# Seven of the 31 taps of conv chunk 1 move from TensorE matmuls to VectorE accumulation

## The chip, the cores and the metric

The kernel runs on the eight cores of one Trainium2 chip. Each core computes one element of the batch by the same program, and the cores exchange nothing. The time of a run is the device time of the slowest core, in microseconds. The profile is one further execution of the same program; its rows are those of core 4, the slowest core of that execution.

## The reference

The model is a trunk of four layers on x of shape (8, 2048, 1024), float32. A layer adds three blocks to x, each behind an RMS norm: a mixer block, a squared-ReLU MLP, and a gated embedding. The mixer projects h to 8192 columns and runs four token mixers of 512 channels (A to D), each multiplied by its part of `w_branch`, gated by a sigmoid, summed, and multiplied by `w_out`. The change lies in mixer A:

```python
a, a_gate = jnp.split(a_in, 2, axis=-1)
ya = causal_depthwise_conv(a * jax.nn.sigmoid(a_gate), conf_dw) + conf_dw_b   # 31 taps, 512 channels
ya = jax.nn.silu(layer_norm(ya, conf_ln_g, conf_ln_b))                        # norm over the 512 channels
```

## The kernel before

Everything is held transposed: channels on the 128 partitions, the 2048 tokens along the free dimension, cut into four token tiles of 512 (`tt`). The 512 channels of mixer A are four chunks `c` of 128. Weights come as slabs into a ring of six buffers, by DMAs that POOL issues. PSUM is eight banks of 128x512, handed out in turn.

The order of the work is the order in which the program lists the operations: each engine executes its own operations in that order, and waits on semaphores where an operation depends on one of another engine. Nothing reorders a queue. An operation that waits therefore holds up all that is listed behind it on its engine.

`branch_A` (layer by layer) goes like this.

- **Inputs of the conv.** In two passes `cp` of two chunks each, TensorE projects the gate and the value (line 188), ACT takes the sigmoid (line 275), and DVE multiplies the two into `G[:, c]` in bf16 (line 277).
- **Chunk 0 on DVE.** The conv of chunk 0 is 31 DVE operations over 128x2048: the first multiplies and adds the bias (line 291), and 30 multiply-accumulate in float32 into `ya32[:, 0, :]` (line 294). They are put in a list, and `emit_taps(n)` moves the next n of them into DVE's order: one behind each of the eight products of pass `cp == 1`, then two behind each diagonal build below. 8 + 12 x 2 = 32 places hold all 31.
- **Chunks 1 to 3 on TensorE.** For each chunk, the taps go in four groups of 8, 8, 8 and 7. DVE writes the group's diagonal matrices, one per tap, into one of the two halves of `DG` (line 306: identity times the tap's weights). TensorE then runs, for each token tile, one 128x128 by 128x512 matmul per tap into the chunk's bank for that tile (line 318). The half is `grp % 2`, so a build must wait until TensorE has finished the group that last read that half. A layer has 12 groups and 372 such matmuls.
- **Evictions.** Behind a chunk's last group ACT reads each of its four banks three times: the value to `ya32` (line 326), a bf16 copy to `Tb` (line 330), and the square into `G`, over the chunk's input (line 333).
- **Chunk 0's copies.** When all is emitted, ACT makes the same bf16 copy and square of chunk 0 from `ya32`, for each token tile (lines 339 and 341). They stand in ACT's order behind the 12 evictions of chunk 3.
- **The norm.** `S1(tt)` is eight TensorE matmuls that sum the copies (line 352) and squares (line 354) of the four chunks, in the order of the chunks. `S23(tt)` takes mean and variance from the two banks (ACT lines 359, 363, 365, DVE line 361), then for each chunk subtracts and scales on DVE (lines 369 and 371) and applies SiLU on ACT into `G` (line 373). The order is S1(0), S1(1), S23(0), S1(2), S23(1), S1(3), S23(2), S23(3).

`merge(l, 0)` follows: for each pair of output chunk and token tile, a gate projection (eight matmuls) and a product with the four chunks of `G` (four matmuls), both on line 188. The product of token tile 0 needs S23(0) whole.

Of the kernel before, what the change touches and what calls it, by code (L numbers as in the profile page):

```python
# [9 lines left out]
ALU = mybir.AluOpType  # L10
# [72 lines left out]
def build_program(n_layers, first_layer=0, do_final=True, dbg_steps=None):  # L83
# [56 lines left out]
    def next_bank():  # L140
        b = state["bank"]
        state["bank"] = (b + 1) % 8
        return b
# [115 lines left out]
    def branch_A(l):  # L259
# [6 lines left out]
        for cp in range(2):  # L266
# [14 lines left out]
            if cp == 0:  # L281
                g_rd = [("G", 0, t_) for t_ in range(TT)] + [("Gpad",)]
                y_wr = []
                for t_ in range(TT):
                    y_wr += Mkeys_f(0, t_)

                def mk_tap(k):
                    wk = vcol(l, V_CW + k)
                    src = G[:, 0, GP - 30 + k:GP - 30 + k + S]
                    if k == 0:  # L290
                        return lambda: P.op("dve", lambda e: e.tensor_scalar(
                            out=ya32[:, 0, :], in0=src, scalar1=wk, scalar2=vcol(l, V_CB + 0), op0=ALU.mult, op1=ALU.add),
                            reads=g_rd + [("vecs",)], writes=y_wr)
                    return lambda: P.op("dve", lambda e: e.scalar_tensor_tensor(  # L294
                        out=ya32[:, 0, :], in0=src, scalar=wk, in1=ya32[:, 0, :], op0=ALU.mult, op1=ALU.add),
                        reads=g_rd + [("vecs",)] + y_wr, writes=y_wr)
                for k in range(31):
                    dve_taps.append(mk_tap(k))
        for c in range(1, 4):
            banks = [next_bank() for _ in range(TT)]  # L300
            for grp in range(4):
                half = grp % 2
                taps = list(range(grp * 8, min(grp * 8 + 8, 31)))
                nt = len(taps)
                k0 = taps[0]
                P.op("dve", lambda e, half=half, nt=nt, k0=k0, c=c: e.tensor_tensor(  # L306
# [2 lines left out]
                    in1=vecs[:, l * NV + V_CW + c * 31 + k0:l * NV + V_CW + c * 31 + k0 + nt].unsqueeze(2).broadcast_to([128, nt, 128]),  # L309
                    op=ALU.mult),  # L310
                    reads=[("ident",), ("vecs",)], writes=[("diag", half)])
                emit_taps(2)
                for tt in range(TT):
                    def fn(e, half=half, taps=taps, tt=tt, c=c, banks=banks):
                        ins = None
                        for i, k in enumerate(taps):
                            c0 = GP + tt * TW - 30 + k
                            ins = e.matmul(ps[banks[tt]][:], lhsT=DG[:, half, i, :], rhs=G[:, c, c0:c0 + TW],  # L318
                                           start=(k == 0), stop=(k == 30))
                        return ins  # L320
                    rd = [("diag", half), ("G", c, tt), ("Gpad",)]
                    if tt > 0:
# [2 lines left out]
            for tt in range(TT):  # L325
                P.op("act", lambda e, c=c, tt=tt, b=banks[tt]: e.activation(
                    out=ya32[:, c, ts(tt)], in_=ps[b][:], func=AF.Identity, bias=vcol(l, V_CB + c)),
                    reads=[("ps", banks[tt]), ("vecs",)], writes=Mkeys_f(c, tt))
                oy = (c * 4 + tt) * 1024
                P.op("act", lambda e, c=c, tt=tt, b=banks[tt], oy=oy: e.activation(  # L330
                    out=Tb[:, oy // 2:oy // 2 + TW], in_=ps[b][:], func=AF.Identity, bias=vcol(l, V_CB + c)),
# [1 line left out]
                P.op("act", lambda e, c=c, tt=tt, b=banks[tt]: e.activation(  # L333
                    out=G[:, c, gs(tt)], in_=ps[b][:], func=AF.Square, bias=vcol(l, V_CB + c)),
                    reads=[("ps", banks[tt]), ("vecs",)], writes=[("G", c, tt)])
        emit_taps(31)
        for tt in range(TT):
            oy = (0 * 4 + tt) * 1024
            P.op("act", lambda e, tt=tt, oy=oy: e.activation(out=Tb[:, oy // 2:oy // 2 + TW], in_=ya32[:, 0, ts(tt)], func=AF.Copy),
                 reads=Mkeys_f(0, tt), writes=Tkeys(oy, 1024))  # L340
            P.op("act", lambda e, tt=tt: e.activation(out=G[:, 0, gs(tt)], in_=ya32[:, 0, ts(tt)], func=AF.Square),
                 reads=Mkeys_f(0, tt), writes=[("G", 0, tt)])
        lnb = {}

        def S1(tt):
# [463 lines left out]
```

How the kernel before makes its waits and increments, by code:

```python
    def emit(eng_name, e):  # L708
        waited = {}
        for o in P.ops[eng_name]:
            for d in o.deps:
                sem, val = d.sig
                key = id(sem)
                if waited.get(key, 0) < val:
                    e.wait_ge(sem, val)
                    waited[key] = val
            if o.fn is None:
                continue
            ins = o.fn(e)
            if o.sig is not None:
                if o.dma is not None:
                    ins.then_inc(o.sig[0], 16)
                else:
                    ins.then_inc(o.sig[0], 1)
```

## Time and profile before

| | us |
|---|---|
| median of 3 runs (lowest to highest) | 5601.42 (5601.36 to 5854.81) |
| the profiled execution | 5631.9 |
| its span, core 4 | 5630.3 |
| spans of the other cores | 5593.8 to 5629.3 |
| PE busy | 5274.5 (94%) |
| DVE busy | 2966.7 (53%) |
| ACT busy | 1406.0 (25%) |

The span is the time from the first to the last instruction of a core. In the rows, PE is TensorE's matmuls, DVE is VectorE, ACT is ScalarE. "Idle before" is how long the engine stood still in front of an instruction, and the arrow names whose completion ended the wait.
### The profile page before, as it was taken

The page shows a single profiled execution, that of the slowest core. Times are in us where ns is not written, and L with a number is a line of the kernel's source. Part 1 is how long each engine was busy: PE and PEld are TensorE (multiplying, and loading weights), DVE is VectorE, ACT ScalarE, POOL GpSimd, SP SyncE. Part 2 cuts the span into 40 slices and gives each one's busy share as a digit, 9 for nine tenths or more (in the row PEclk, how much of TensorE's full clock was granted, in tenths as well). Part 3 has the DMA queues.
Part 4 walks back from the last instruction along what each step waited for, and adds up shares of the span by engine and source line. Part 5 has one row for each costly group of instructions (what it writes and reads, how often), then busy time and mean ns, then how long its engine had stood idle before and what let it go on. Part 6 is the DMA issues. An engine that isn't in the chain of part 4 may idle for free.

```text
span 5630.3 us, 72590 instructions; the slowest of 8 cores (5593.8 to 5630.3 us)
## 1 busy us (share of the span) xinstructions
PE 5274.5 (94%) x24100; PEld 2371.4 (42%) x24100; DVE 2966.7 (53%) x4110; ACT 1406.0 (25%) x2289; POOL 289.9 (5%) x342
## 2 busy tenths in 40 slices
PE   6899999999889999999988999999989899999997
PEld 2344544444334454444433445444434344544442
DVE  5515655436752565534674356543478335663447
ACT  2421112112342111212234211222132421122123
POOL 0000000000000000000000000000000000000000
PEclk9889999999889999999988999999999899999997
DMA  5022232332302332333130232233321123233322
GB/s 104 4 27 34 35 40 34 38 38 34 36 4 29 38 37 33 42 38 46 19 36 12 31 38 36 35 37 38 42 29 23 15 31 42 31 38 38 38 34 72
DMA packets 326571, 198.07 MB, mean 35 GB/s; under 512 B 6080, under 2 KB 318400, under 8 KB 325184
## 3 DMA queue, kind: packets, MB, share of 16 engines
q0 software_dynamic: 320032, 175.20, 26.2%
q1 hardware_dynamic: 6176, 18.23, 0.9%
q8 instruction: 204, 3.34, 0.3%
q14 instruction: 159, 1.30, 0.1%
HBM read 360.19 MB, written 8.39 MB: 65 GB/s over the span
## 4 chain that ended last, share of the span: by engine, by line
PE 86%; DVE 7%; ACT 4%; issue 2%; DMA 1%; DVEq 0%; SPq 0%; ACTq 0%
PE ps L188 79%; PE ps L318 6%; DVE hT_sb L247 2%; DVE TF_sb L238 2%; ACT TB_sb L231 1%; PE ps L233 1%; DMA xT_sb<-xT 1%; DVE T_sb L541 1%; DVE small_sb L533 0%; DVE TF_sb L369 0%; DVE TF_sb L371 0%; ACT L373 0%; ACT L363 0%; DVE xT_sb L242 0%; DVE xT_sb L582 0%
## 5 line engine op out<-in xcount | busy, mean ns | idle before, releaser
L188 PE MATMUL ps<-hT_sb,ring_sb 128*128 128x512 bf16 x12800 | 2961.7, 386 | 119.5 <-DVE TF_sb L369 87.9
L188 PEld LDWEIGHTS ps<-hT_sb,ring_sb 128*128 128x128 bf16 x12800 | 1264.6, 99 | 1675.2 <-issue 257.1
L188 PE MATMUL ps<-M_sb,ring_sb 128*128 128x512 bf16 x5120 | 1118.4, 381 | 0.0
L188 PEld LDWEIGHTS ps<-M_sb,ring_sb 128*128 128x128 bf16 x5120 | 502.9, 98 | 607.3 <-issue 10.2
L598 DVE TENSOR_TENSOR M_sb<-ps,TF_sb 128x512 bf16<-128x512 f32 x512 | 353.0, 692 | 506.3 <-ACT TF_sb L596 506.2
L596 ACT ACTIVATE TF_sb<-ps 128x512 f32<-128x512 f32 x512 | 305.8, 597 | 1248.0 <-PE ps L188 1209.1
L623 DVE TENSOR_TENSOR xT_sb<-ps,xT_sb 128x512 f32<-128x512 f32 x512 | 349.9, 691 | 456.6 <-PE ps L188 456.6
L398 ACT ACTIVATE TF_sb<-ps 128x512 f32<-128x512 f32 x512 | 305.3, 597 | 1014.6 <-PE ps L188 949.4
L188 PE MATMUL ps<-G_sb,ring_sb 128*128 128x512 bf16 x2048 | 537.7, 386 | 0.0
L404 DVE TENSOR_TENSOR TF_sb<-ps,TF_sb 128x512 f32<-128x512 f32 x384 | 265.6, 692 | 484.8 <-PE ps L188 470.8
L231 ACT ACTIVATE TB_sb<-xT_sb 128x512 bf16<-128x512 f32 x416 | 240.3, 621 | 464.3 <-PE ps L233 402.9
L318 PE MATMUL ps<-G_sb,diag_sb 128*128 128x512 bf16 x1488 | 329.3, 384 | 17.8 <-DVE diag_sb L306 17.8
L233 PE MATMUL ps<-TB_sb,ones_sb 128*128 128x512 bf16 x416 | 188.4, 480 | 157.4 <-ACT TB_sb L231 145.3
L188 PEld LDWEIGHTS ps<-G_sb,ring_sb 128*128 128x128 bf16 x2048 | 203.7, 99 | 252.9 <-issue 29.9
L406 DVE TENSOR_TENSOR M_sb<-M_sb,TF_sb 128x512 bf16<-128x512 bf16 x384 | 266.1, 693 | 40.6 <-DVE TF_sb L404 0.9
L294 DVE SCALAR_TENSOR_TENSOR M_sb<-G_sb,vecs_sb,M_sb 128x2048 f32<-128x2048 bf16 x120 | 281.6, 2347 | 4.6
L238 DVE RECIPROCAL TF_sb<-TF_sb 128x512 f32<-128x512 f32 x52 | 174.2, 3350 | 180.2 <-ACT TF_sb L236 180.2
L247 DVE SCALAR_TENSOR_TENSOR hT_sb<-xT_sb,vecs_sb,TF_sb 128x512 bf16<-128x512 f32 x384 | 258.7, 746 | 5.4 <-DVE TF_sb L238 0.6
L179 POOL DMA_DIRECT2D ring_sb<-w_in x128 | 112.6, 885 | 2537.5 <-PE ps L188 2497.5
L318 PEld LDWEIGHTS ps<-G_sb,diag_sb 128*128 128x128 bf16 x1488 | 145.5, 98 | 201.6 <-issue 28.5
L401 DVE TENSOR_TENSOR M_sb<-ps,TF_sb 128x512 bf16<-128x512 f32 x128 | 87.9, 691 | 235.4 <-PE ps L188 230.8
L233 PEld LDWEIGHTS ps<-TB_sb,ones_sb 128*128 128x128 bf16 x416 | 41.6, 100 | 301.8 <-issue 296.1
(100 smaller groups left out, 2345.2 us busy)
## 6 DMA issues: line engine op xcount, KB each, us to landing
ring_sb<-w_in POOLq DMA_DIRECT2D x128, 512.0 KB, 9.0
ring_sb<-w_up POOLq DMA_DIRECT2D x64, 512.0 KB, 7.5
ring_sb<-w_down POOLq DMA_DIRECT2D x64, 512.0 KB, 6.8
ring_sb<-w_branch POOLq DMA_DIRECT2D x32, 512.0 KB, 8.4
xT_sb<-xT SPq DMA_DIRECT2D x8, 1024.0 KB, 28.7
ring_sb<-w_out POOLq DMA_DIRECT2D x16, 512.0 KB, 5.9
ring_sb<-w_ple_gate POOLq DMA_DIRECT2D x16, 512.0 KB, 7.6
outT<-xT_sb SPq DMA_DIRECT2D x4, 2048.0 KB, 6.9
```

What stands on the lines that cost most here:

```text
L188: ins = e.matmul(out_ap, lhsT=l, rhs=r, start=(i == 0), stop=(i == n - 1))
L231: P.op("act", lambda e, j=j, tt=tt, tb=tb: e.activation(out=TB[:, tb, :], in_=xT[:, j, ts(tt)], func=AF.Square), reads=[("x", j, tt)], wri ...
L233: P.op("pe", lambda e, j=j, tb=tb, bank=bank: e.matmul(ps[bank][:], lhsT=ones[:], rhs=TB[:, tb, :], start=(j == 0), stop=(j == NJ - 1)), r ...
L238: P.op("dve", lambda e, tf=tf: e.reciprocal(out=TF[:, tf, :], in_=TF[:, tf, :]), reads=[("TF", tf)], writes=[("TF", tf)])
L247: P.op("dve", lambda e, j=j, tt=tt, tf=tf: e.scalar_tensor_tensor(out=hT[:, j, ts(tt)], in0=xT[:, j, ts(tt)], scalar=vcol(l, gcol + j), in ...
L294: return lambda: P.op("dve", lambda e: e.scalar_tensor_tensor(out=ya32[:, 0, :], in0=src, scalar=wk, in1=ya32[:, 0, :], op0=ALU.mult, op1= ...
L318: ins = e.matmul(ps[banks[tt]][:], lhsT=DG[:, half, i, :], rhs=G[:, c, c0:c0 + TW], start=(k == 0), stop=(k == 30))
L398: P.op("act", lambda e, tf=tf, b=bgt: e.activation(out=TF[:, tf, :], in_=ps[b][:], func=AF.Sigmoid), reads=[("ps", bgt)], writes=[("TF", tf)])
L406: P.op("dve", lambda e, tf=tf, j=j, tt=tt: e.tensor_tensor(out=Mb[:, j, ts(tt)], in0=Mb[:, j, ts(tt)], in1=TF[:, tf, :], op=ALU.add), read ...
L596: P.op("act", lambda e, tf=tf, bank=bank: e.activation(out=TF[:, tf, :], in_=ps[bank][:], func=AF.Relu), reads=[("ps", bank)], writes=[("T ...
L598: P.op("dve", lambda e, tf=tf, bank=bank, oc=oc, tt=tt: e.tensor_tensor(out=Mb[:, oc, ts(tt)], in0=ps[bank][:], in1=TF[:, tf, :], op=ALU.m ...
L623: P.op("dve", lambda e, bank=bank, j=j, tt=tt: e.tensor_tensor(out=xT[:, j, ts(tt)], in0=ps[bank][:], in1=xT[:, j, ts(tt)], op=ALU.add), r ...
```

## The change

Chunk 1 keeps only taps 0 to 23 on TensorE, in three groups instead of four; the fourth group (taps 24 to 30) with its diagonal build is gone, and the bank is closed by tap 23. ACT evicts chunk 1 to `ya32` only. The seven other taps are put behind chunk 0's in the list of DVE taps, each a multiply-accumulate over 128x2048 of `ya32[:, 1, :]` from `G[:, 1]`, in the same form as line 294. Three taps instead of two are listed behind each diagonal build. Because `G[:, 1]` is still read by these taps, chunk 1's bf16 copy and square are no longer made from the bank behind chunk 1's conv, but at the end, from `ya32`, in a loop that does chunk 0's four token tiles and then chunk 1's four.

```diff
--- before.py
+++ after.py
@@ -296,11 +296,15 @@
                         reads=g_rd + [("vecs",)] + y_wr, writes=y_wr)
                 for k in range(31):
                     dve_taps.append(mk_tap(k))
+        PE_TAPS1 = 24
         for c in range(1, 4):
             banks = [next_bank() for _ in range(TT)]
+            last_tap = (PE_TAPS1 - 1) if c == 1 else 30
             for grp in range(4):
                 half = grp % 2
-                taps = list(range(grp * 8, min(grp * 8 + 8, 31)))
+                taps = [k for k in range(grp * 8, min(grp * 8 + 8, 31)) if k <= last_tap]
+                if not taps:
+                    continue
                 nt = len(taps)
                 k0 = taps[0]
                 P.op("dve", lambda e, half=half, nt=nt, k0=k0, c=c: e.tensor_tensor(
@@ -309,14 +313,14 @@
                     in1=vecs[:, l * NV + V_CW + c * 31 + k0:l * NV + V_CW + c * 31 + k0 + nt].unsqueeze(2).broadcast_to([128, nt, 128]),
                     op=ALU.mult),
                     reads=[("ident",), ("vecs",)], writes=[("diag", half)])
-                emit_taps(2)
+                emit_taps(3)
                 for tt in range(TT):
-                    def fn(e, half=half, taps=taps, tt=tt, c=c, banks=banks):
+                    def fn(e, half=half, taps=taps, tt=tt, c=c, banks=banks, last_tap=last_tap):
                         ins = None
                         for i, k in enumerate(taps):
                             c0 = GP + tt * TW - 30 + k
                             ins = e.matmul(ps[banks[tt]][:], lhsT=DG[:, half, i, :], rhs=G[:, c, c0:c0 + TW],
-                                           start=(k == 0), stop=(k == 30))
+                                           start=(k == 0), stop=(k == last_tap))
                         return ins
                     rd = [("diag", half), ("G", c, tt), ("Gpad",)]
                     if tt > 0:
@@ -326,6 +330,8 @@
                 P.op("act", lambda e, c=c, tt=tt, b=banks[tt]: e.activation(
                     out=ya32[:, c, ts(tt)], in_=ps[b][:], func=AF.Identity, bias=vcol(l, V_CB + c)),
                     reads=[("ps", banks[tt]), ("vecs",)], writes=Mkeys_f(c, tt))
+                if c == 1:
+                    continue
                 oy = (c * 4 + tt) * 1024
                 P.op("act", lambda e, c=c, tt=tt, b=banks[tt], oy=oy: e.activation(
                     out=Tb[:, oy // 2:oy // 2 + TW], in_=ps[b][:], func=AF.Identity, bias=vcol(l, V_CB + c)),
@@ -333,13 +339,28 @@
                 P.op("act", lambda e, c=c, tt=tt, b=banks[tt]: e.activation(
                     out=G[:, c, gs(tt)], in_=ps[b][:], func=AF.Square, bias=vcol(l, V_CB + c)),
                     reads=[("ps", banks[tt]), ("vecs",)], writes=[("G", c, tt)])
-        emit_taps(31)
-        for tt in range(TT):
-            oy = (0 * 4 + tt) * 1024
-            P.op("act", lambda e, tt=tt, oy=oy: e.activation(out=Tb[:, oy // 2:oy // 2 + TW], in_=ya32[:, 0, ts(tt)], func=AF.Copy),
-                 reads=Mkeys_f(0, tt), writes=Tkeys(oy, 1024))
-            P.op("act", lambda e, tt=tt: e.activation(out=G[:, 0, gs(tt)], in_=ya32[:, 0, ts(tt)], func=AF.Square),
-                 reads=Mkeys_f(0, tt), writes=[("G", 0, tt)])
+            if c == 1:
+                g_rd1 = [("G", 1, t_) for t_ in range(TT)] + [("Gpad",)]
+                y_wr1 = []
+                for t_ in range(TT):
+                    y_wr1 += Mkeys_f(1, t_)
+
+                def mk_tap1(k):
+                    wk = vcol(l, V_CW + 31 + k)
+                    src = G[:, 1, GP - 30 + k:GP - 30 + k + S]
+                    return lambda: P.op("dve", lambda e: e.scalar_tensor_tensor(
+                        out=ya32[:, 1, :], in0=src, scalar=wk, in1=ya32[:, 1, :], op0=ALU.mult, op1=ALU.add),
+                        reads=g_rd1 + [("vecs",)] + y_wr1, writes=y_wr1)
+                for k in range(PE_TAPS1, 31):
+                    dve_taps.append(mk_tap1(k))
+        emit_taps(64)
+        for c01 in (0, 1):
+            for tt in range(TT):
+                oy = (c01 * 4 + tt) * 1024
+                P.op("act", lambda e, tt=tt, oy=oy, c01=c01: e.activation(out=Tb[:, oy // 2:oy // 2 + TW], in_=ya32[:, c01, ts(tt)], func=AF.Copy),
+                     reads=Mkeys_f(c01, tt), writes=Tkeys(oy, 1024))
+                P.op("act", lambda e, tt=tt, c01=c01: e.activation(out=G[:, c01, gs(tt)], in_=ya32[:, c01, ts(tt)], func=AF.Square),
+                     reads=Mkeys_f(c01, tt), writes=[("G", c01, tt)])
         lnb = {}
 
         def S1(tt):
```

## Rows read from the trace of the kernel before

**Rows 1.** The page: busy time by engine, and the chain that ended last.

```profile
PE 5274.5 (94%) x24100; PEld 2371.4 (42%) x24100; DVE 2966.7 (53%) x4110; ACT 1406.0 (25%) x2289; POOL 289.9 (5%) x342
...
PE 86%; DVE 7%; ACT 4%; issue 2%; DMA 1%; DVEq 0%; SPq 0%; ACTq 0%
```

**Rows 2.** Stretches of layer 1: busy us of each engine, granted clock, DMA share, GB/s.

```profile
137.00:208.00 71.00, 71.00 (x329) 31.78 (x328) 55.49 (x30) 19.13 (x29) 0.00 (x0) 1.00 0.00 1
209.00:213.50 4.50, 0.00 (x0) 0.00 (x0) 0.00 (x0) 4.13 (x7) 0.00 (x0) 0.79 0.00 0
214.00:218.50 4.50, 4.50 (x12) 1.47 (x12) 0.60 (x1) 3.73 (x8) 0.00 (x0) 0.50 0.02 4
```

**Rows 3.** Timeline of PE, layer 1: start, us, line, count, idle before and releaser.

```profile
126.71 82.16 PE L318 MATMUL ps<-G_sb,diag_sb 128*128 128x512 bf16 x372 [4.45 <-DVE diag_sb L306]
213.76 0.58 PE L352 MATMUL ps<-T_sb,c_sb 128*128 128x512 bf16 x1 [4.89 <-ACT T_sb L339]
```

**Rows 4.** Timeline of DVE, layer 1's conv; columns as above.

```profile
125.24 1.22 DVE L306 TENSOR_TENSOR diag_sb<-ident_sb,vecs_sb 128x1024 bf16<-128x1024 bf16 x1
126.38 4.80 DVE L294 SCALAR_TENSOR_TENSOR M_sb<-G_sb,vecs_sb,M_sb 128x2048 f32<-128x2048 bf16 x2
131.10 1.22 DVE L306 TENSOR_TENSOR diag_sb<-ident_sb,vecs_sb 128x1024 bf16<-128x1024 bf16 x1
...
149.23 1.23 DVE L306 TENSOR_TENSOR diag_sb<-ident_sb,vecs_sb 128x1024 bf16<-128x1024 bf16 x1 [0.63 <-PE ps L318]
...
162.22 1.23 DVE L306 TENSOR_TENSOR diag_sb<-ident_sb,vecs_sb 128x1024 bf16<-128x1024 bf16 x1 [0.98 <-PE ps L318]
...
195.99 1.09 DVE L306 TENSOR_TENSOR diag_sb<-ident_sb,vecs_sb 128x896 bf16<-128x896 bf16 x1 [0.98 <-PE ps L318]
```

**Rows 5.** Groups by line, layer 2 (1440 to 1720 us): count, busy, mean ns, idle.

```profile
L294 DVE SCALAR_TENSOR_TENSOR M_sb<-G_sb,vecs_sb,M_sb 128x2048 f32<-128x2048 bf16 x30 | 70.4, 2347 | 1.1
...
L306 DVE TENSOR_TENSOR diag_sb<-ident_sb,vecs_sb 128x1024 bf16<-128x1024 bf16 (+1 forms) x12 | 14.3, 1190 | 6.1 <-PE ps L318 5.9
...
L330 ACT ACTIVATE T_sb<-ps,vecs_sb 128x512 bf16<-128x512 f32 x12 | 8.3, 688 | 1.1
...
L339 ACT ACTIVATE T_sb<-M_sb 128x512 bf16<-128x512 f32 x4 | 2.5, 618 | 0.0
```

**Rows 6.** Timeline of ACT, layer 1: first eviction, and the conv's end.

```profile
150.74 0.69 ACT L326 ACTIVATE M_sb<-ps,vecs_sb 128x512 f32<-128x512 f32 x1 [29.50 <-PE ps L318]
...
204.43 0.69 ACT L326 ACTIVATE M_sb<-ps,vecs_sb 128x512 f32<-128x512 f32 x1 [18.17 <-PE ps L318]
...
213.00 0.62 ACT L339 ACTIVATE T_sb<-M_sb 128x512 bf16<-128x512 f32 x1
213.52 0.62 ACT L341 ACTIVATE G_sb<-M_sb 128x512 bf16<-128x512 f32 x1
...
217.16 0.58 ACT L359 ACTIVATE LNR_sb<-ps 128x512 f32<-128x512 f32 x1
```

**Rows 7.** Timeline of PE, layer 1: the first product of the merge.

```profile
226.73 3.57 PE L188 MATMUL ps<-hT_sb,ring_sb 128*128 128x512 bf16 x8 [3.54 <-DVE TF_sb L369]
230.09 1.91 PE L188 MATMUL ps<-G_sb,ring_sb 128*128 128x512 bf16 x4
```

**Rows 8.** Timeline of PE, layer 2: a short wait in a busy stretch.

```profile
1748.13 0.38 PE L425 MATMUL ps<-wsm_sb,ones_sb 128*128 128x512 bf16 x1 [2.27 <-DVE wsm_sb L422]
1748.35 7.07 PE L188 MATMUL ps<-hT_sb,ring_sb 128*128 128x512 bf16 x32
1755.25 0.58 PE L188 MATMUL ps<-T_sb,pws_sb 128*128 128x496 bf16 x2
```

**Rows 9.** Timeline of PE: the conv's matmuls in layers 2 and 4.

```profile
1535.25 82.38 PE L318 MATMUL ps<-G_sb,diag_sb 128*128 128x512 bf16 x372 [4.45 <-DVE diag_sb L306]
...
4293.27 82.38 PE L318 MATMUL ps<-G_sb,diag_sb 128*128 128x512 bf16 x372 [4.45 <-DVE diag_sb L306]
```

## The prediction

> **What bounds the kernel now.** I read the page first. TensorE is busy for 94% of the span and holds 86% of the chain that ended last; VectorE is busy for 53% [rows 1]. That invites moving work from TensorE to VectorE. But these are shares of the whole program, and the change touches some 90 us in each of four layers, so I went to those. The stretches of layer 1 say that in the steady part of the conv (137 to 208 us) TensorE works for all of 71.00 us at granted clock 1.00 (its 2.4 GHz level), and VectorE is already busy for 55.49, or 78% [rows 2]. The timelines give the rest. TensorE's 372 conv matmuls run from 126.71 to 208.87 without a break [rows 3]. VectorE builds a diagonal group in 1.22 us, and a build with its two taps takes 131.10 - 125.24 = 5.86 us [rows 4], against about 6.9 us of TensorE work per group. So TensorE is the bound and VectorE keeps ahead by about one microsecond per group: that is the 0.63 to 0.98 us which it stands idle in front of a build, until TensorE frees the half [rows 4]. The sum of it in a layer is 5.9 us [rows 5]. **5.9 us is all the room there is**, and the change asks for seven taps of 2.347 us [rows 5], 16.4 us.
>
> Behind the conv stands a stretch bound by ACT: 12 evictions from 204.43 to 213.00, eight copies and squares of chunk 0 from 213.00 to 217.16, then the norm's first step, line 359, at once [rows 6]. TensorE waits 4.89 us in it [rows 3].
>
> **The change, part by part** (layer 1; the conv of layers 2 and 4 has the same start and length within 0.3 us [rows 9], and I multiply by four).
>
> *TensorE's saving.* 32 matmuls of this shape follow one another in 1755.25 - 1748.35 = 6.90 us [rows 8], 0.2156 each. 7 taps x 4 token tiles = 28 are removed: 6.04 us. This is worth 6.04 only if TensorE stays the bound.
>
> *VectorE's load.* A tap in a row of taps costs (5.86 - 1.14) / 2 = 2.36 us, the build's 1.14 being 126.38 - 125.24 [rows 4]. With three taps a group takes 5.86 + 2.36 = 8.22 us, against 6.90 on TensorE. VectorE becomes the bound. I follow its builds. The first is at 125.24 as before (pass two still places eight taps), the next ones at 133.46 and 141.68. Here a second wait comes in. Chunk 1 now has three groups, with halves 0, 1, 0, and chunk 2 begins with half 0 again: the double buffer is broken once in each layer. TensorE's third group can start 1.47 us behind its build (126.71 against 125.24 [rows 3, 4]), at 143.15, and ends at 150.05; before, a build followed the end of the matmuls by some 0.2 us (my estimate from counting matmuls up to 149.23 and 162.22 [rows 4]). So chunk 2's first build starts at about 150.25 rather than 141.68 + 8.22 = 149.90: 0.35 lost. Queued behind it on VectorE are all later taps and builds. The remaining seven steps of 8.22, one of them with a 7-tap build (1.09 instead of 1.22 [rows 4]), bring the last build to 207.66. Its matmuls start 1.09 + 0.25 later, at 209.00, and end at 215.04. Before, the conv's last group started at 208.87 - 0.17 - 6.04 = 202.66 (0.17 is what the last matmul runs on, 7.07 - 6.90 [rows 8]). **The conv's end moves out by 6.3 us.** All 31 + 7 = 38 taps are placed by then (8 + 11 x 3 = 41 places), so no tap is left for the end, and the last build is VectorE's last work.
>
> The removed 7-tap build (1.09 us) is in that sum, since there are 10 steps instead of 11. That chunk 1's taps wait for ACT's eviction of chunk 1 costs nothing: they come behind chunk 0's last tap, in the third chunk, more than 30 us after the eviction.
>
> *ACT in the middle.* Chunk 1's eight copies and squares there (0.69 us each [rows 5]) go. ACT stood idle 29.50 us before the first eviction and 18.17 before chunk 3's [rows 6], so this gains nothing.
>
> *ACT at the end.* Eight copies and squares are added. Chunk 0's four pairs take 217.16 - 213.00 = 4.16 us [rows 6], and chunk 1's four pairs stand behind them in ACT's order. S1(0) needs chunk 1's first pair, and line 359 stands behind all of them. S1(0) would begin, wait for chunk 1's square, and then need five matmuls at the slow level (some 0.42 us each; the granted clock in that stage was 0.50, the 1.2 GHz level [rows 2], and eight matmuls behind such a wait start 230.09 - 226.73 = 3.36 us apart in all [rows 7]): it is through some 0.5 us before ACT comes free. So ACT's order decides, and the price is 4.16 us in full. Nothing covers it: the merge's first matmuls already wait for the norm's chain (3.54 us [rows 7]), and the chain keeps its length.
>
> *Clock.* TensorE now stands idle for 8.22 - 6.90 = 1.32 us in front of most groups, and for about 1.65 once. The nearest row is a wait of 2.27 us in a busy stretch: the 32 matmuls behind it ran in 7.07 us, at full level [rows 8]. So I take no loss. The other bound is a drop in front of the last group: eight matmuls then take those 3.36 us where 1.73 would do, 1.6 us more per layer. A drop elsewhere is mostly absorbed, since a group of 6.90 + 1.63 is only 0.3 longer than VectorE's.
>
> *Sum.* 6.3 + 4.16 = 10.5 us per layer, 42 in four. The profiled execution took 5631.9 us, 0.5% above the median; with 42 more it would be 5673.9. On the median of 5601.4 this gives **5643 us, 0.75% slower**.
>
> The Trainium skill, page "TensorE: Matmul & The Clock Gate", section "A second HAM failure mode: psum-queue depth-cycling", speaks against my clock term: there, short TensorE pauses between groups of matmuls made the clock swing between its levels, and throughput suffered. By that rule the sum would be the second rival's; by the row it is the forecast's.
>
> **The rivals.**
>
> 1. *VectorE stays ahead, the saving is real.* For it: VectorE is 53% busy over the span, and a 128x2048 tap could prove cheaper on chunk 1. Against: same form, 30 instances at 2.347 us mean, and 5.9 us of room. Time: -6.04 + 4.16 = -1.9 us a layer, 5594; with ACT's copies hidden too, -24 us, 5577. Chance 0.06.
> 2. *The clock swings.* Every short pause drops TensorE's level. A group then costs 6.90 + 1.63 = 8.53, a little over VectorE's 8.22, so that TensorE is the bound again at a poorer pace: eight full groups x 0.31 and 1.6 in the last give 1.6 to 4.1 us a layer on top, 5650 to 5660. For it: short waits in this kernel are sometimes followed by matmuls at the low level, as behind the 4.45 us in front of the conv, whose 372 matmuls take 82.16 us [rows 3] where 372 x 0.2156 is 80.2. Against: the row of 2.27 us. It is the rule of the Trainium skill named above, whose case no run here shows yet. Chance 0.10.
> 3. *The clock stays low for the whole conv*, the case on the far side. TensorE's 344 matmuls would take 0.42 each, 144 us instead of 82, plus ACT's 4.16: 67 us a layer, 5868, 4.8% slower. It decides if TensorE, 84% busy (6.90 of 8.22), is not held at full level. Against: at the low level a group takes 13.4 us, VectorE is then far ahead, TensorE runs without a pause, and without a pause it came back to full level early in this conv (1.00 from 137 us on [rows 2]). Chance 0.03.
> 4. *The longer conv shows, but ACT's copies do not* (chunk 3's sums turn out to be what S1(0) waits for). Then 6.3 x 4 = 25 us, 5627. Against: line 359 starts the moment ACT's last square is issued [rows 6]. Chance 0.08.
>
> That the change does not do what it says can be left out: the count of places shows where each tap falls.
>
> **How the numbers follow.** The forecast has 0.73. Its own range is 5630 to 5657: the clock bound adds 6, the steps of 8.22 could be 0.1 off each, and executions differ by some. Rivals 2 and 4 lie beside it, so 5620 to 5665 takes in those three and leaves out 1 and 3 with a little of the tails. By 2% (about what a measurement of this kernel tells from no change), faster means below 5489: no case reaches it, 0.01. Slower means above 5713: rival 3 and something unforeseen, 0.04. Within 2%: 0.95.
>
> **What would show it.** In the changed profile: 11 builds per layer with no wait for TensorE except in front of chunk 2's first; three taps between builds; TensorE waiting for line 306 about ten times in each layer, 1.3 us each, where now it waits once; the last conv matmul about 6.3 us later behind the first; 16 copies and squares behind chunk 3's evictions, and line 359 directly after them, 10.5 us later relative to the conv's start. I am wrong if TensorE's conv still runs without a break (rival 1), if its matmuls in the conv follow at 0.42 us (2, 3), or if line 359 comes before ACT's last square.

## The result

| us | before | after |
|---|---|---|
| median of 10 runs (lowest to highest) | 5896.78 (5601.36 to 6617.71) | 5837.42 (5654.91 to 6581.19) |
| undisturbed runs | 5601.4 to 5604.1 | 5654.9 to 5657.2 |
| ratio of undisturbed runs | | 1.0096, 95% interval 1.0080 to 1.0112 |
| profiled execution: slowest core | 5630.3 | 5655.7 |

In half or more of the executions of every kernel some cores ran at a lower granted clock than the others, so the medians compare nothing; the undisturbed runs are those without that, and they alone make this ratio, but not all ratios further down. The change makes the kernel **0.96% slower, some 54 us**; 42 us were forecast.

The page of the changed kernel, busy time and the chain that ended last (compare [rows 1]):

```profile
PE 5237.8 (93%) x23988; PEld 2353.7 (42%) x23988; DVE 3026.1 (54%) x4134; ACT 1401.4 (25%) x2289; POOL 289.2 (5%) x342
...
PE 82%; DVE 9%; ACT 4%; issue 4%; DMA 1%; DVEq 0%; ACTq 0%; SPq 0%
```

The work moved as intended: 112 matmuls fewer, VectorE's busy time up by 59 us. The chain shows what came of it: TensorE's share falls from 86 to 82%, VectorE's rises from 7 to 9% (the chain of before was of another core, and "issue", time in which an engine waits for nothing that the profile shows, is up from 2 to 4%).

Stretches of layer 1 on core 5, the slowest, columns as in [rows 2]: the conv, and the new work of ACT.

```profile
137.00:208.00 71.00, 60.15 (x274) 25.80 (x273) 68.69 (x35) 10.67 (x16) 0.00 (x0) 1.00 0.00 1
222.00:228.50 6.50, 3.45 (x9) 1.11 (x9) 0.00 (x0) 6.50 (x14) 0.00 (x0) 0.50 0.00 0
```

In the conv the two engines have changed places. TensorE was busy for 71.00 of 71.00 us and now is for 60.15; VectorE went from 55.49 to 68.69, 97%. The granted clock stayed 1.00 (2.4 GHz). The second stretch belongs to ACT, at granted clock 0.50 (1.2 GHz).

Timeline of VectorE in layer 1 (compare [rows 4]):

```profile
125.47 1.22 DVE L310 TENSOR_TENSOR diag_sb<-ident_sb,vecs_sb 128x1024 bf16<-128x1024 bf16 x1
126.61 7.26 DVE L294 SCALAR_TENSOR_TENSOR M_sb<-G_sb,vecs_sb,M_sb 128x2048 f32<-128x2048 bf16 x3
133.79 1.22 DVE L310 TENSOR_TENSOR diag_sb<-ident_sb,vecs_sb 128x1024 bf16<-128x1024 bf16 x1
...
142.09 1.22 DVE L310 TENSOR_TENSOR diag_sb<-ident_sb,vecs_sb 128x1024 bf16<-128x1024 bf16 x1
...
150.66 1.23 DVE L310 TENSOR_TENSOR diag_sb<-ident_sb,vecs_sb 128x1024 bf16<-128x1024 bf16 x1 [0.17 <-PE ps L322]
...
208.87 1.08 DVE L310 TENSOR_TENSOR diag_sb<-ident_sb,vecs_sb 128x896 bf16<-128x896 bf16 x1
```

Timeline of TensorE in layer 1 (compare [rows 3]):

```profile
126.94 15.38 PE L322 MATMUL ps<-G_sb,diag_sb 128*128 128x512 bf16 x64 [4.44 <-DVE diag_sb L310]
143.46 7.09 PE L322 MATMUL ps<-G_sb,diag_sb 128*128 128x512 bf16 x32 [1.14 <-DVE diag_sb L310]
152.14 7.09 PE L322 MATMUL ps<-G_sb,diag_sb 128*128 128x512 bf16 x32 [1.59 <-DVE diag_sb L310]
...
185.62 7.09 PE L322 MATMUL ps<-G_sb,diag_sb 128*128 128x512 bf16 x32 [2.20 <-ACT G_sb L339]
...
210.10 6.22 PE L322 MATMUL ps<-G_sb,diag_sb 128*128 128x512 bf16 x28 [1.09 <-DVE diag_sb L310]
...
221.21 0.58 PE L373 MATMUL ps<-T_sb,c_sb 128*128 128x512 bf16 x1 [4.88 <-ACT T_sb L360]
```

The 372 matmuls without a break are broken into groups. A build follows the one before by 8.32 us (125.47 to 133.79) and 8.30 (133.79 to 142.09), and from the third group on TensorE stands idle in front of every group: nine waits of 0.92 to 2.20 us in this layer. The longest comes behind chunk 2's last group, which has only 28 matmuls; the view puts it down to ACT's square of chunk 2, which these matmuls do not read, and their build ended at 185.36, 0.26 us before they start. The conv takes 216.32 - 126.94 = 89.4 us instead of 82.2.

Timeline of ACT behind the conv (compare [rows 6]):

```profile
220.44 0.62 ACT L360 ACTIVATE T_sb<-M_sb 128x512 bf16<-128x512 f32 x1
...
224.60 0.61 ACT L360 ACTIVATE T_sb<-M_sb 128x512 bf16<-128x512 f32 x1
...
228.75 0.57 ACT L380 ACTIVATE LNR_sb<-ps 128x512 f32<-128x512 f32 x1
```

Chunk 0's four pairs take 4.16 us, chunk 1's 4.15, and the norm's first step, now line 380, follows at once.

To add this up I cut each layer, in the traces of both kernels, at four points: first and last conv matmul, first and fourth norm step, next layer's conv (in layer 4 the end). The cores are two near the time of undisturbed runs; each number is a difference of start or end times in the trace. The same four pieces are used throughout:

| layers 1, 2, 3, 4 (us) | before, core 3 (span 5599.9) | after, core 2 (5651.8) |
|---|---|---|
| conv | 82.2, 82.4, 82.4, 82.4 | 89.4, 89.0, 89.4, 89.0 |
| conv's end to the norm | 8.3 each | 12.4, 12.4, 12.7, 12.4 |
| the four norm steps | 33.3 each | 33.3 each |
| the rest | 1254.2, 1255.3, 1254.9, 1213.2 | 1256.9, 1254.9, 1257.9, 1216.4 |

Conv and tail together are 44.3 us longer, close to the 42 of the sum. The last row adds **8.8 us in a place that the change does not touch** (+2.8, -0.4, +3.1, +3.3). The two make 53.0; less the 1.2 by which core 2's first conv starts earlier, that is the difference of the spans, 51.9, to 0.1. On the slowest core, 5, the last row is 11.5 longer (+3.1, +2.2, +3.0, +3.3). The cores differ: its sum is 4972 to 4978 us on the six cores of before other than 4 and 5, and 4977 to 4989 on the eight of the changed kernel, where core 0 has next to no loss.

Where those 8.8 us are, TensorE's timeline behind the wait of [rows 8] shows, in layers 1 and 2 of core 2:

```profile
350.71 0.38 PE L446 MATMUL ps<-wsm_sb,ones_sb 128*128 128x512 bf16 x1 [2.27 <-DVE wsm_sb L443]
350.96 8.75 PE L188 MATMUL ps<-hT_sb,ring_sb 128*128 128x512 bf16 x32
...
1741.15 0.38 PE L446 MATMUL ps<-wsm_sb,ones_sb 128*128 128x512 bf16 x1 [2.27 <-DVE wsm_sb L443]
1741.36 7.07 PE L188 MATMUL ps<-hT_sb,ring_sb 128*128 128x512 bf16 x32
```

and in layer 2 of core 5, of the same execution:

```profile
1743.80 0.38 PE L446 MATMUL ps<-wsm_sb,ones_sb 128*128 128x512 bf16 x1 [2.27 <-DVE wsm_sb L443]
1744.02 8.75 PE L188 MATMUL ps<-hT_sb,ring_sb 128*128 128x512 bf16 x32
```

The same wait of 2.27 us, in one program, is followed by 32 matmuls in 7.07 or in 8.75 us. Core 2 has 8.75 in layers 1, 3 and 4, the layers with the loss, and 7.07 in layer 2, which has none. It is the clock: the first 3.44 us of the two groups on core 2, columns as in [rows 2], have granted clock 0.53 and 1.00.

```profile
350.96:354.40 3.44, 3.44 (x10) 1.32 (x10) 1.40 (x4) 0.00 (x0) 0.00 (x0) 0.53 0.59 39
1741.36:1744.80 3.44, 3.44 (x17) 1.56 (x16) 2.33 (x10) 0.60 (x1) 0.00 (x0) 1.00 0.65 48
```

The first merge gives the remainder, here in layer 1. Before, core 3:

```profile
260.24 3.29 PE L188 MATMUL ps<-hT_sb,ring_sb 128*128 128x512 bf16 x8 [6.51 <-DVE TF_sb L369]
263.37 1.03 PE L188 MATMUL ps<-G_sb,ring_sb 128*128 128x512 bf16 x4
264.24 1.89 PE L188 MATMUL ps<-hT_sb,ring_sb 128*128 128x512 bf16 x8
```

After, core 2:

```profile
270.39 3.57 PE L188 MATMUL ps<-hT_sb,ring_sb 128*128 128x512 bf16 x8 [6.82 <-DVE TF_sb L390]
273.75 1.91 PE L188 MATMUL ps<-G_sb,ring_sb 128*128 128x512 bf16 x4
275.46 2.19 PE L188 MATMUL ps<-hT_sb,ring_sb 128*128 128x512 bf16 x8
```

The third row starts 4.00 us behind the first before and 5.07 after: the same work stays at the 1.2 GHz pace for longer. In every layer with the loss, on cores 2 and 5, the matmuls are 0.9 to 1.4 us late (against core 3 of before, counted from the fourth norm step) when the gating weights come, 2.6 to 3.1 behind the 32 matmuls, and 2.2 to 3.3 at the layer's end: these two places are nearly the whole of it.

### The profile page after: what moved, and what is told of

It is laid out like the page before. It is cut to its first block, busy times and chain, and to the rows that moved or that the text cites. A ratio compares the mean times of both kernels' runs of the same rounds, so it can differ in the third digit from the quotient of the medians.

```text
span 5655.7 us, 72370 instructions; the slowest of 8 cores (5643.2 to 5655.7 us)
## 1 busy us (share of the span) xinstructions
PE 5237.8 (93%) x23988; PEld 2353.7 (42%) x23988; DVE 3026.1 (54%) x4134; ACT 1401.4 (25%) x2289; POOL 289.2 (5%) x342
## 4 chain that ended last, share of the span: by engine, by line
PE 82%; DVE 9%; ACT 4%; issue 4%; DMA 1%; DVEq 0%; ACTq 0%; SPq 0%
PE ps L188 80%; DVE M_sb L294 3%; ACT TB_sb L231 1%; PE ps L233 1%; DVE TF_sb L238 1%; DVE hT_sb L247 1%; DVE M_sb L351 1%; DMA xT_sb<-xT 1%; PE ps L322 1%; DVE T_sb L562 0%; DVE small_sb L554 0%; DVE TF_sb L390 0%; DVE TF_sb L392 0%; ACT L394 0%; ACT L384 0%
## 5 line engine op out<-in xcount | busy, mean ns | idle before, releaser
L322 PE MATMUL ps<-G_sb,diag_sb 128*128 128x512 bf16 x1376 | 310.4, 384 | 64.1 <-DVE diag_sb L310 55.3
L322 PEld LDWEIGHTS ps<-G_sb,diag_sb 128*128 128x128 bf16 x1376 | 132.1, 98 | 242.5 <-issue 91.3
```

## The experiments

Theory: VectorE's 8.3 us per group set the conv's pace, ACT's order adds 4.1 us behind it, and the remainder is clock behind the norm that goes with where the work falls in time. Rivals: the broken order of the two halves costs more than it seems; and the remainder belongs to the wait of 2.27 us itself.

**Only the ACT part** (all 31 taps of chunk 1 on TensorE, two taps per build; chunk 1's copies stay at the end).

```diff
-        PE_TAPS1 = 24
+        PE_TAPS1 = 31
...
-                emit_taps(3)
+                emit_taps(2)
```

> All 31 taps of chunk 1 stay on TensorE and two DVE taps stand behind each diagonal build, as in the kernel before; only chunk 1's bf16 copies and squares move to the end. Theory: TensorE's conv keeps its 82 us without a break, and the norm's first ACT step comes 4.16 us later in each layer, so 5602 + 17 = 5619 us, give or take some 9 us from where the short waits later in the layer fall on TensorE's clock. Rival (the copies are hidden behind chunk 3's sums): the time of the kernel before, 5602.

Measured: 5651.0 to 5654.9 (two more of 5678.9 and 5711.8), ratio 1.0074 (1.0004 to 1.0145). Cores 4 to 7 set the time of the profiled execution, 5651.0; cores 0 to 3 end at 5615.6 to 5618.2, where those of before have 5593.8 to 5599.9. On cores 0 to 3 the conv takes 82.1 to 82.4 us as before and the end to the norm 12.4, and the cores are some 19 us longer. The 4.1 us per layer are ACT's order alone.

**Two taps per build instead of three**, so that VectorE is no bound.

```diff
-                emit_taps(3)
+                emit_taps(2)
```

> The changed kernel with two DVE taps behind each build instead of three; the eight taps left over stand behind the last build. Theory (VectorE's 8.3 us per group holds up the builds, not the number of its taps): a group is 5.9 us of VectorE against 6.9 of TensorE again, the conv ends 6.0 us earlier than in the kernel before, the left-over taps (8 x 2.36 = 19 us) end before ACT asks for chunk 1, and with 4.16 us for the copies a layer gains 1.9 us: 5594, give or take 9 for the clock. Rival (seven more taps cost their time wherever they stand, since VectorE has 5.9 us of room): about the time of the changed kernel, 5640 to 5660.

Measured: 5619.0 and 5619.3; the ratio, 1.0056 (1.0013 to 1.0099), has five more runs of 5646.6 to 5678.3 in it. I missed by 25 us. VectorE, then TensorE, then ACT, layer 1 of core 0:

```profile
148.22 1.23 DVE L310 TENSOR_TENSOR diag_sb<-ident_sb,vecs_sb 128x1024 bf16<-128x1024 bf16 x1 [6.54 <-PE ps L322]
...
191.68 7.25 DVE L294 SCALAR_TENSOR_TENSOR M_sb<-G_sb,vecs_sb,M_sb 128x2048 f32<-128x2048 bf16 x3
198.85 17.08 DVE L351 SCALAR_TENSOR_TENSOR M_sb<-G_sb,vecs_sb,M_sb 128x2048 f32<-128x2048 bf16 x7
```

```profile
125.50 22.60 PE L322 MATMUL ps<-G_sb,diag_sb 128*128 128x512 bf16 x94 [4.44 <-DVE diag_sb L310]
149.70 53.85 PE L322 MATMUL ps<-G_sb,diag_sb 128*128 128x512 bf16 x243 [1.59 <-DVE diag_sb L310]
```

```profile
216.02 0.63 ACT L360 ACTIVATE T_sb<-M_sb 128x512 bf16<-128x512 f32 x1 [4.10 <-DVE M_sb L351]
...
220.19 0.57 ACT L380 ACTIVATE LNR_sb<-ps 128x512 f32<-128x512 f32 x1
```

TensorE does run in two pieces, and the conv falls to 78.1 us. But with VectorE ahead the broken order of the halves shows: chunk 2's first build waits 6.54 us for TensorE's third group. And ten taps stand behind the last build: they end at 215.9, and ACT waits 4.10 us for the last. So the end to the norm becomes 16.6 us (17.0 in layer 2). I had counted on eight taps that end before ACT asks for chunk 1.

**The halves alternate across chunks**, on top of it.

```diff
+        gcount = 0
...
-                half = grp % 2
+                half = gcount % 2
...
+                gcount += 1
```

> The kernel with two DVE taps behind each build, and the halves of the diagonal buffer alternating over all 11 groups of a layer instead of starting anew with each chunk. Theory (that kernel missed its 5594 us because VectorE stood 6.5 us in front of chunk 2's first build, so that the left-over taps ended 4.1 us after ACT had asked for chunk 1): no such wait, conv 76.4 us instead of 78.1, the norm's first ACT step 12.4 us behind the conv instead of 16.6, so 88.8 us from the conv's start against 90.7 before: 5594 us, give or take 9 for where TensorE's clock falls later. Rival (the left-over taps are late for another reason): 16 to 17 us behind the conv, 5608 or more.

Measured: 5618.2 to 5619.9; the ratio, 0.9985 (0.9953 to 1.0018), has runs of before from 5600 to 5660 under it and says little. The long wait is gone and the conv takes 76.3 us, as expected. The end to the norm stays 16.6: VectorE's last taps and ACT, layer 1 of core 2:

```profile
197.04 17.08 DVE L353 SCALAR_TENSOR_TENSOR M_sb<-G_sb,vecs_sb,M_sb 128x2048 f32<-128x2048 bf16 x7
```

```profile
214.21 0.63 ACT L362 ACTIVATE T_sb<-M_sb 128x512 bf16<-128x512 f32 x1 [4.10 <-DVE M_sb L353]
```

The two taps listed behind the last build stand at the end too, which makes ten of the eight that I had counted. They end at 214.1, whatever the order in front of them, and the rival's reading of this run was the right one.

**The wait of 2.27 us filled** with nine useless matmuls, so that TensorE is not idle in front of the gating weights.

```diff
+        for _ in range(9):
+            P.op("pe", lambda e, bank=bank: e.matmul(ps[bank][:], lhsT=ident[:], rhs=hT[:, 0, ts(3)], start=True, stop=True),
+                 reads=[("h", 0, 3), ("ident",)], writes=[("ps", bank)])
```

> The changed kernel with nine matmuls of no use (their result is overwritten) in TensorE's 2.27 us wait for the masked gating weights, once in each layer. Theory (some 9 us of the loss are TensorE falling to its low level at later short waits, since the change moved them in time): the 32 matmuls behind this wait take 7.07 us in every layer, where now they take 8.75 in two or three; 1.68 us in three or four layers, 5656 - 5 to 7 = 5650. Rival (that part of the loss is something else, transfers or contention): 5656, with 8.75 us in the same layers.

Measured: 5652.7 to 5655.3 (one more of 5680.4), ratio 1.0080 (1.0044 to 1.0116), against 1.0096 for the change: no gain, as in the rival, but with 7.07 us. TensorE's timeline of core 2, layer 1, the filled wait and a stretch in branch D (mixer D, later in the layer):

```profile
351.84 0.38 PE L449 MATMUL ps<-wsm_sb,ones_sb 128*128 128x512 bf16 x1 [0.22 <-DVE wsm_sb L443]
352.05 7.07 PE L188 MATMUL ps<-hT_sb,ring_sb 128*128 128x512 bf16 x32
...
706.31 2.60 PE L188 MATMUL ps<-hT_sb,ring_sb 128*128 128x512 bf16 x8 [1.07 <-DVE G_sb L589]
...
709.13 2.69 PE L188 MATMUL ps<-hT_sb,ring_sb 128*128 128x512 bf16 x8
```

and the changed kernel, core 2, the same two places of branch D:

```profile
706.93 1.89 PE L188 MATMUL ps<-hT_sb,ring_sb 128*128 128x512 bf16 x8 [0.41 <-DVE G_sb L586]
...
708.87 1.89 PE L188 MATMUL ps<-hT_sb,ring_sb 128*128 128x512 bf16 x8
```

The 32 matmuls take 7.07 us in all four layers, 1.68 less. Yet the rest of the layers is as in the changed kernel (1256.9, 1255.0, 1257.8, 1217.2): two groups of eight in branch D that took 1.89 us each now take 2.60 and 2.69: the first starts 0.62 us earlier than in the changed kernel, and what stands behind the second starts 1.07 later (711.89 against 710.82). What was gained is lost again some 350 us later, in each of the three layers, so the wait is where the loss showed, not its only cause.

**A mere delay.** Nothing of the change; VectorE does useless work in front of the conv's first build, one reciprocal in one kernel, three reciprocals and two products in another (its diff repeats the first's lines). TensorE's wait in front of the conv, 4.45 us before, is 7.65 and 16.21, so the delays are 3.2 us a layer (3.35 were planned) and 11.8 (11.3 planned).

```diff
+                if c == 1 and grp == 0:
+                    P.op("dve", lambda e: e.reciprocal(out=TF[:, 0, :], in_=TF[:, 0, :]),
+                         reads=[("TF", 0)], writes=[("TF", 0)])
```

> The kernel before with one DVE operation of no use (a reciprocal of a scratch tile, 3.35 us) in front of each layer's first diagonal build; nothing else is changed. Theory (the same instructions behind the norm cost 0 to 3.5 us per layer more or less, by where their short waits fall on TensorE's clock): conv and norm keep 82.4, 8.3 and 33.3 us, each layer starts its conv 3.35 us later, and the stretch behind the norm changes by one to several us in at least one layer beyond those 3.35, with the 32 matmuls behind the gating weights at 8.7 us instead of 7.1 somewhere; 5602 + 13 = 5615, give or take 9. Rival (it depends on the changed kernel's own work, not on time): each stretch as in the kernel before, to 0.3 us, 5615.4.

> The kernel before with 11.3 us of DVE operations of no use (three reciprocals and two products of a scratch tile) in front of each layer's first build, about what the change adds to a layer. Theory (the same instructions behind the norm cost up to 3.5 us more or less per layer, by where their short waits fall on TensorE's clock): conv, norm as in the kernel before; the stretch behind the norm differs from the kernel before by more than 1.5 us, beyond the delay, in at least two of the four layers on most cores; where it is longer, the 32 matmuls behind the gating weights take 8.7 us instead of 7.1 or the merge starts at the low level for longer. 5602 + 45 = 5647, give or take 12. Rival: each stretch as before to 0.3 us, 5647.

Measured for 3.2 us: 5613.4 to 5615.5 (one more of 5669.8), ratio 0.9987 (0.9944 to 1.0030); that is 13 to 15 beyond before's lowest, 5600.5, and 4 x 3.2 = 12.8 are the delay itself. Measured for 11.8 us: 5656.1 to 5660.1 (one more of 5717.0), ratio 1.0088 (1.0016 to 1.0160); 4 x 11.8 = 47 are the delay itself, and 8 to 12 remain beyond before's lowest, 5600.7.

With the delay taken off, the rest of a layer differs from core 3 of before by -3.5 to +2.0 us in the first kernel and by -3.5 to +4.0 in the second. The size alone shows little, since the undisturbed cores of before differ among themselves by up to 3.7 us in a layer. Two things show more. In layer 3 of the first kernel all eight cores have 1251.4 to 1251.6 us where those of before have 1252.8 to 1254.9. And the drop behind the wait of 2.27 us comes back without any of the change: on core 0 of the first kernel in layer 2, and in the second on five of eight cores, where the 32 matmuls take 8.45 to 8.48 us in one or two layers. TensorE in the first kernel, layer 2 of core 0:

```profile
1723.98 0.38 PE L428 MATMUL ps<-wsm_sb,ones_sb 128*128 128x512 bf16 x1 [2.27 <-DVE wsm_sb L425]
1724.24 8.75 PE L188 MATMUL ps<-hT_sb,ring_sb 128*128 128x512 bf16 x32
```

Before, the six undisturbed cores have 7.07 in all four layers. So a shift in time is enough to move the clock at this place, without the work of the change (the delay does lengthen one wait of TensorE as well, some 200 us earlier). The convs of the second kernel are also up to 1.3 us longer, behind the longer wait in front of them. Which sign a shift gives I could not foretell: the rests of the four layers add up to -6.2 to -1.1 us on the cores of the first kernel and to -2.7 to +8.0 on those of the second, so that a delay of the size of the change brings a loss like its 8.8 on one core of eight only.

**ACT's copies given slots inside the norm**, tile by tile, two pairs (one tile) ahead, the sums each one step later.

```diff
+        todo = [(c01, tt, sq) for tt in range(TT) for c01 in (0, 1) for sq in (False, True)]
...
+        some(4)
...
+            some(1)
...
+                if c in (1, 2):
+                    some(1)
```

> The changed kernel with ACT's 16 copies and squares ordered by token tile: the four of tile 0 first, then the norm's first step, and the four of the next tile one by one where ACT waits inside the norm of the tile before. Theory (ACT's order is what delays the norm): the first ACT step of the norm comes about 4.5 us behind chunk 3's last eviction instead of 8.3, 3.8 us less per layer, 5656 - 15 = 5641. Rival (the norm is bound elsewhere, or the slots lengthen its chain): 5656 or more.

Measured: 5645.2 to 5647.0, ratio 1.0046 (1.0011 to 1.0081). The time is near the expected 5641, for another reason: the end to the norm falls from 12.4 to 8.4 us as meant, but the four norm steps grow from 33.3 to 37.1. TensorE and ACT, layer 1 of core 4:

```profile
228.66 0.58 PE L383 MATMUL ps<-G_sb,c_sb 128*128 128x512 bf16 x1 [3.31 <-ACT G_sb L363]
232.35 0.58 PE L381 MATMUL ps<-T_sb,c_sb 128*128 128x512 bf16 x1 [3.10 <-ACT T_sb L360]
```

```profile
236.10 0.60 ACT L388 ACTIVATE LNR_sb<-ps 128x512 f32<-128x512 f32 x1 [1.17 <-PE ps L381]
```

The sums of a tile wait for copies that now stand in between, and ACT waits for the sums: the 4 us come back inside. What was gained came from the rest of the layers (1250.9, 1253.9, 1254.5 and 1213.2 on this core, less than before the change in three of them), the term that I cannot steer.

**Two tiles ahead** and the sums in their old order, otherwise like the slots above:

```diff
-        some(4)
+        some(8)
```

> The changed kernel with ACT's copies and squares of token tiles 0 and 1 ahead of the norm, and those of tiles 2 and 3 one by one in ACT's waits inside the norm of tiles 0 and 1. Theory (with one tile ahead, the norm's sums of the next tile waited for the last copy, which gave the 3.8 us back): first ACT step of the norm 8.4 to 8.7 us behind the conv instead of 12.4, the norm's four tiles 33.3 us apart as before, so 4 us less per layer on the same conv of 89 us: 5640 us, give or take 9. Rival (any ACT work inside the norm lengthens it): 35 to 37 us for the norm and 5645 to 5655.

Measured: 5665.0 to 5666.1 (one more of 5694.2), ratio 1.0079 (1.0037 to 1.0120), both set by cores 2 and 3, 5663.7 and 5663.8 in the profiled execution; the six others end at 5627.5 to 5635.1 there, against 5643.2 to 5655.7 for the change. The end to the norm is 8.4 us and the norm 33.3: with two tiles done first, the other eight steps fit beside the norm at no cost.

**What the other changes together give.** Five taps on VectorE instead of seven, two per build (none behind chunk 1's short group), alternating halves, ACT's slots with two tiles ahead, and the first two builds in front of the second input pass, so that the conv's first group doesn't wait.

```diff
         for cp in range(2):
+            if cp == 1:
+                build(0, 8, 0, 1)
+                build(1, 8, 8, 1)
...
+        PE_TAPS1 = 26
...
+                if not (c == 1 and grp < 2):
+                    build(half, nt, k0, c)
+                emit_taps(0 if (c == 1 and grp == 3) else 2)
```

> Five of chunk 1's taps on DVE (26 stay on TensorE), two taps behind each build and none behind chunk 1's last short group, halves alternating, ACT's copies ordered as with two tiles first, and chunk 1's first two builds ahead of the second projection pass, so that TensorE goes into the conv without a wait. Theory (builds are what TensorE needs in time; taps may come later): TensorE's 4.4 us wait and its slow start go, conv about 76 us, norm's first step some 8.7 us behind it, 10 us less per layer than the kernel before: 5560 us, give or take 9. Rival (VectorE is then late with the taps): the norm's first step 11 us or more behind the conv and 5575 to 5590.

Measured: one undisturbed run, 5574.8, and no ratio; 5560 were expected. The conv takes 76.9 us, but ACT still waits 2.30 for the last taps (the end to the norm 10.8), close to the rival. So, with `PE_TAPS1 = 27`, four taps on VectorE:

> The version with the builds ahead, with four of chunk 1's taps on DVE instead of five. Theory (with five taps ACT waits 2.3 us for the last taps; with four, seven taps are left behind the last build and ACT finds chunk 1 ready): no such wait, the norm's first ACT step 86.2 us behind the conv's start instead of 87.7, 5569 us, give or take 9. Rival (TensorE's extra tap, 0.9 us per layer, is what counts): 5577.

Measured: 5577.1 twice, and 5601.0 and 5604.7, both set by cores 4 and 5; ratio **0.9927 (0.9886 to 0.9967)**: faster than both kernels. Three of the four executions of before under that ratio took 5631 to 5632; lowest against lowest, 5577.1 to 5600.7, it is 0.996. The norm's first step comes 86.1 us behind the conv's start, as expected, but the time is the rival's, 8 us above the 5569 expected. And the same without any split (`PE_TAPS1 = 31`, chunk 1's taps, copies and squares where they were):

> The version with the builds ahead and ACT's copies inside the norm, but without the split: all 31 taps of chunk 1 stay on TensorE, chunk 1's copies are made from its banks as in the kernel before. It tells how much of the 27 us which the version with five taps gained is due to the split. Theory (the gain is TensorE's wait and slow start in front of the conv, 4.4 + 2.0 us per layer, and the split itself is worth next to nothing, because what it takes off TensorE comes back as late taps and ACT work): conv 80.4 us, norm's first ACT step 8.3 us behind it, 6.4 us less per layer than the kernel before: 5576 us, give or take 9. Rival (the split carries the gain): 5590 or more.

Measured: 5583.0 and 5586.9, no ratio; 5576 were expected. TensorE, layer 1 of core 0, four taps and no split:

```profile
120.60 14.02 PE L332 MATMUL ps<-G_sb,diag_sb 128*128 128x512 bf16 x64
134.92 63.38 PE L332 MATMUL ps<-G_sb,diag_sb 128*128 128x512 bf16 x292 [0.30 <-DVE diag_sb L268]
```

```profile
120.60 14.02 PE L332 MATMUL ps<-G_sb,diag_sb 128*128 128x512 bf16 x64
134.93 66.84 PE L332 MATMUL ps<-G_sb,diag_sb 128*128 128x512 bf16 x308 [0.31 <-DVE diag_sb L268]
```

The wait of 4.45 us in front of the conv [rows 3] is gone in both, and with it the slow start: 64 matmuls in 14.02 us instead of 15.38 in the changed kernel. Without the split the end to the norm and the norm stay at 8.2 and 33.3 us, so this is what gives most of the gain: 5601 to 5583. The split then takes 3.5 us off each conv, 14 in all, of which only some 6 reach the end (5583.0 to 5577.1; the two have no interval between them); on core 0 the rest of the layers takes 8 us more with it.

## Why the prediction was right, and where it failed

The direction and the mechanism of the conv and its end held; the sum was 12 us short: 2 in its terms (44.3 for 42), and most of the remainder, 8.8 us on core 2 and 11.5 on the slowest core, in one that I had set to zero. That the undisturbed times, 5654.9 to 5657.2, still reach the upper end of the forecast's own range, 5657, is luck: its 6 us of clock were meant for the conv's last group, which lost nothing. They also lie in the second rival's 5650 to 5660, but the loss that it priced was in the conv.

- *TensorE's saving is lost because VectorE becomes the bound:* right. The saved 28 matmuls a layer became waits. The two-taps kernels show the converse, a conv of 78.1 and 76.3 us once VectorE has less between two builds. The first rival failed on the room of 5.9 us, as argued.
- *A group of 8.22 us, the conv's end 6.3 later:* right in kind, slightly small. The pitch of a tap is (133.79 - 126.61) / 3 = 2.39 instead of 2.36, the group 8.3, and the conv grew by 7.2, 6.6, 7.0 and 6.6: 27.4 for 25.2.
- *The broken double buffer costs 0.35:* right here (a wait of 0.17, the build 0.27 late), because VectorE is late anyway. With VectorE ahead it is a wait of 6.54 us: a cost that the larger one hid.
- *ACT adds 4.16 in full:* right: 4.1 us in layers 1, 2 and 4 and 4.4 in layer 3, and 4.1 to 4.2 without the split.
- *No loss by the clock in the conv:* right in the sum. Behind waits of 0.6 to 1.6 us the groups of 32 took 7.09 us on every core and in every layer, granted clock 1.00 in the stretch of layer 1, so the second and third rivals fell. Behind the one wait of 2.2 us in each layer the clock did drop in 11 of 32 cases (eight cores, four layers), seven of them in layer 2, here on core 2 (granted clock 0.56 in the first 3.44 us):

```profile
1576.11 15.70 PE L322 MATMUL ps<-G_sb,diag_sb 128*128 128x512 bf16 x64 [2.24 <-ACT G_sb L339]
1592.38 7.09 PE L322 MATMUL ps<-G_sb,diag_sb 128*128 128x512 bf16 x32 [0.57 <-DVE diag_sb L310]
```

The two groups ran without a wait between them, 1.68 us slower than the 14.02 at full level, as much as 8.75 is above 7.07, and the next wait shrank to 0.57; the conv took 89.0 us like layer 4's. That is the absorption which the prediction named. The rule that stood behind the second rival (the Trainium skill, page "TensorE: Matmul & The Clock Gate", section "A second HAM failure mode: psum-queue depth-cycling") did not show in the conv beyond this: behind the shorter waits its groups kept their pace.
- **The step that failed: "So I take no loss", the clock term.** I took 7.07 us behind a wait of 2.27 from one row [rows 8] and looked for a loss only in the changed 90 us. On core 2 the same wait gave 8.75 in three of four layers once everything in front of it had moved by 11 us or more, and the first merge lost about another microsecond: 8.8 us in stretches with not one changed instruction. The row from before did not hold when its place moved. That a delay alone can bring this drop is shown; why it falls where it does is not: filling the wait moved the loss to branch D, and the two delays moved the rest of a layer by -3.5 to +4.0, on most cores without the whole loss. What decides the level at a given place stays open.
- *The fourth rival (ACT's copies hidden)* fell, since line 380 follows ACT's last square; slots with two tiles ahead would have made it true.

## What to carry to other kernels

Before work is moved to an engine with a low busy share, count its idle time in the stage itself, per group, and count what then stands behind the last group. Where an order by hand leaves copies at the end of a stage, give them slots beside the next chain, far enough ahead that its inputs are never late. And a change that shifts later work in time can cost or gain a few microseconds in untouched stretches by TensorE's clock; keep that in the range, since one row at full level does not exclude it.

## What the runs showed that I had not expected

One program, in one execution, showed both 7.07 and 8.75 us for the same 32 matmuls behind the same wait of 2.27 us, on different cores; still, its undisturbed times lie within 2.3 us of each other. Behind waits of 2.2 us inside the conv it showed both as well, 21 times full level and 11 times the drop, while none of the waits of 0.6 to 1.6 us there was followed by one.
